# Second-table rows weighed by ScalarE and added through accumulating transposes, in a ring of seven

**Profiler page.** How to read it: one execution, slowest core, us unless ns; L and a number is a source line. 1 busy time by engine, 2 the same in 40 slices (tenths; PEclk the granted TensorE clock), 3 DMA queues, 4 the chain that set the end, 5 groups by cost and what they waited for, 6 DMA issues and landing times. The chain is left out here.

```text
span 3851.6 us, 40057 instructions
## 1 busy us (share of the span) xinstructions
PE 3243.2 (84%) x12680; PEld 1885.7 (49%) x12680; DVE 2752.6 (71%) x6292; ACT 959.3 (25%) x1957; POOL 2446.7 (64%) x2164
## 2 busy tenths in 40 slices
PE   8897597899878799788788799999888779786877
PEld 7576364555445366344465256555556335222433
DVE  1636878887688987767678986788768878745443
ACT  2421122333122223223212222233311223112211
POOL 0002455777776656767776654777877677778773
PEclk9778898999989999988789999998999999999999
DMA  5025898999999899988999989999999999999996
GB/s 183 34 77 192 284 334 300 361 351 353 378 378 410 316 346 377 358 310 325 361 365 405 357 293 332 357 344 326 378 367 366 395 353 379 409 370 339 383 397 247
DMA packets 331042, 1269.90 MB, mean 330 GB/s; under 512 B 38336, under 2 KB 39616, under 8 KB 313808
## 3 DMA queue, kind: packets, MB, share of 16 engines
q0 software_dynamic: 299520, 1090.65, 75.7%
q1 hardware_dynamic: 31312, 176.67, 11.9%
HBM read 1259.74 MB, written 7.44 MB: 329 GB/s over the span
## 5 line engine op out<-in xcount | busy, mean ns | idle before, releaser
L854 PE MATMUL Y<-GV,DIAG 128*128 128x512 f32 x3296 | 1694.8, 649 | 396.3 <-DMA GV<-in_vtab,IDX 344.1
L1040 POOL DMA_INDIRECT GU<-in_utab,IDX x1024 | 1178.6, 1151 | 575.5 <-issue 270.0
L1040 POOL DMA_INDIRECT GV<-in_vtab,IDX x1024 | 1167.9, 1140 | 531.6 <-issue 252.4
L1792 DVE SCALAR_TENSOR_TENSOR GU<-GU,X 128x1024 f32<-128x1024 f32 x1024 | 1237.8, 1224 | 335.1 <-DMA GU<-in_utab,IDX 333.4
L854 PEld LDWEIGHTS Y<-GV,DIAG 128*128 128x128 f32 x3296 | 632.5, 204 | 1224.5 <-issue 960.4
L549 PE MATMUL A<-XT,WR 128*128 128x264 f32 (+1 forms) x2496 | 586.1, 392 | 27.7 <-issue 15.4
L549 PEld LDWEIGHTS A<-XT,WR 128*128 128x128 f32 x2496 | 486.7, 196 | 154.9 <-issue 81.6
L1296 ACT ACTIVATE DIAG<-C,WGT 128x128 f32<-128x128 f32 x824 | 298.1, 391 | 511.2 <-PE Y L854 312.7
L1837 DVE SCALAR_TENSOR_TENSOR YS<-GV,WGT,YS 128x1024 f32<-128x1024 f32 x200 | 258.8, 1294 | 44.9 <-DMA GV<-in_vtab,IDX 26.6
L768 PE MATMUL D<-WR,R 96*128 96x256 f32 (+3 forms) x800 | 191.3, 397 | 20.8 <-POOL R L1014 20.8
L768 PEld LDWEIGHTS D<-WR,R 96*128 96x128 f32 (+3 forms) x800 | 142.6, 180 | 77.0 <-POOL R L1014 22.7
(11 more groups left out here) (214 smaller groups left out, 2950.7 us busy)
## 6 DMA issues: line engine op xcount, KB each, us to landing
WR<-in_wstream SPq DMA_DIRECT2D x96, 1024.0 KB, 8.0
WR<-in_wstream SPq DMA_DIRECT2D x36, 1280.0 KB, 9.4
GU<-in_utab,IDX POOLq DMA_INDIRECT x1024, 7.0
GV<-in_vtab,IDX POOLq DMA_INDIRECT x1024, 7.0
R<-in_lnp SPq DMA_DIRECT2D x14, 512.0 KB, 8.9
SS<-in_st_in SPq DMA_DIRECT2D x12, 384.0 KB, 6.3
out_st_s<-SS SPq DMA_DIRECT2D x12, 384.0 KB, 6.7
WR<-in_wstream SPq DMA_DIRECT2D x16, 256.0 KB, 6.9
```

The lines of the kernel that those rows point to most:

```text
L854: last = nc.tensor.matmul(Y[0:rows, c], scaled, GV[:, v % RV, c], start=(j == 0), stop=(j == end - 1))
L1040: pool.indirect_dma_start(ring[:, i % places, :], None, table, bass.IndirectOffsetOnAxis(ap=idx, axis=0)).then_inc(fetched[i % places], 16)
L1792: nc.vector.scalar_tensor_tensor(out=u, in0=u, scalar=1.0, in1=X[:, tile_of(g), :], op0=ALU.mult, op1=ALU.mult, accum_out=SCORE[:, g % 2, ...
```

**Old kernel.**

- three runs: 3848.83, 3856.82, 3865.52 us, median 3856.82
- span of the profiled execution (core 0): 3851.6 us
- TensorE busy: 3243.2 us (84%)
- VectorE busy: 2752.6 us (71%)
- GpSimd busy: 2446.7 us (64%)
- ScalarE busy: 959.3 us (25%)
- moved by DMA: 1269.90 MB, mean 330 GB/s
- of it in 0 to 60, 60 to 225, 225 to 600 us: at 202, 61, 243 GB/s: 12 + 10 + 91 = 113 MB
- TensorE's granted clock, 400 us stretches from 600 us on: 0.88 to 0.96 of full

**Computes.**

```python
def expert_block(args):
    xc, ec, gc = args
    act = jax.nn.gelu(jnp.einsum('thkd,td->thk', u_tab[ec], xc), approximate=False)
    return jnp.einsum('thk,thkd->td', gc * act, v_tab[ec])
...
x = layer_norm(ALPHA * x + mix, ln1_g[i], ln1_b[i])
x = layer_norm(ALPHA * x + peer_ffn(x, ...), ln2_g[i], ln2_b[i])
```

**Patch.** ScalarE multiplies every second-table row of a group by its weights, in place in GV. TensorE then transposes the row's eight blocks of 128x128 into Y with accumulation, so that Y holds the sum transposed. At the end of a group ScalarE and VectorE copy a half of Y each into YT, TensorE turns the eight blocks back into Y, and VectorE adds Y to X. VectorE adds no rows any more; the diagonals and YS are gone, and their space goes to a seventh place of GV and to YT. ScalarE works one row ahead instead of three. Two constants are cut or dropped to save space (the mask of a scan; WS8 is set to zero once and only its diagonal written), and one small tile, EF, becomes part of SEL. Decode rows are added by matmul as before.

```diff
-RU, RV = 6, 6
-NDIAG = 6
+RU, RV = 6, 7
 LAG = 24
-AHEAD = 3
+AHEAD = 1
...
             def accumulate(v):
                 kind, g, j = ROWS[v]
-                if VEC[v]:
-                    return
+                row = GV[:, v % RV, :]
                 if j == 0 and v:
                     pe.wait_ge(sems["y_read"], groups_before(v))
                 if kind == "b":
-                    pe.wait_ge(sems["diag_ready"], DIAG_NO[v] + 1)
-                    scaled, rows, end = DIAG[:, DIAG_NO[v] % NDIAG, :], 128, SLOTS
+                    pe.wait_ge(sems["v_scaled"], SCALED_NO[v])
+                    for k in range(KT):
+                        c = slice(k * 128, (k + 1) * 128)
+                        last = nc.tensor.matmul(Y[:, c], row[:, c], ident, start=(j == 0 and k % 4 == 0),
+                                                stop=(j == SLOTS - 1 and k % 4 == 3), is_transpose=True)
...
+            def turn_back(g):
+
+                for half, copied in enumerate(("yt_act", "yt_dve")):
+                    pe.wait_ge(sems[copied], g + 1)
+                    for k in range(4 * half, 4 * half + 4):
+                        c = slice(k * 128, (k + 1) * 128)
+                        last = nc.tensor.transpose(Y[:, c], YT[:, c], ident)
+                last.then_inc(sems["y_back"], 1)
...
-                if t >= LAG:
+                ended = ends_group(t - 1 - LAG)
+                if ended is not None:
+                    turn_back(ended)
+                    work.run(t)
+                if 0 <= t - LAG < NROW:
                     accumulate(t - LAG)
                 work.run(t)
...
             def fetch_v(i):
-                if i >= RV and VEC[i - RV]:
-                    pool.wait_ge(sems["v_added"], VEC_NO[i - RV])
-                elif i >= RV:
-                    pool.wait_ge(sems["v_used"], PE_NO[i - RV])
+                if i >= RV:
+                    pool.wait_ge(sems["v_used"], i - RV + 1)
                 fetch(GV, vtab, v_fetched, RV, i)
...
-            def diagonal(v):
+            def scale(v):
                 kind, g, j = ROWS[v]
-                if v not in DIAG_NO:
+                if kind != "b":
                     return
                 if j % TOPK == 0:
                     act.wait_ge(sems["w_ready"], PH * g + j // TOPK + 1)
-                k = DIAG_NO[v]
-                if k >= NDIAG:
-                    act.wait_ge(sems["v_used"], PE_NO[DIAGONALS[k - NDIAG]])
-                nc.scalar.activation(DIAG[:, k % NDIAG, :], ident, ACT.Copy, scale=WGT[:, g % 2, j:j + 1]) \
-                    .then_inc(sems["diag_ready"], 1)
...
+                act.wait_ge(v_fetched[v % RV], 16 * (v // RV + 1))
+                row = GV[:, v % RV, :]
+                nc.scalar.activation(row, row, ACT.Copy, scale=WGT[:, g % 2, j:j + 1]).then_inc(sems["v_scaled"], 1)
+
+            def copy_sum(g, v):
+
+                act.wait_ge(sems["v_used"], v + 1)
+                nc.scalar.activation(YT[:, 0:512], Y[:, 0:512], ACT.Copy).then_inc(sems["yt_act"], 1)
...
-            def add_row(v):
-
-                _, g, j = ROWS[v]
-                dve.wait_ge(sems["sum_begun"], SHARED.index(g) + 1)
-                dve.wait_ge(v_fetched[v % RV], 16 * (v // RV + 1))
-                dve.drain()
-                nc.vector.scalar_tensor_tensor(out=YS[:, :], in0=GV[:, v % RV, :], scalar=WGT[:, g % 2, j:j + 1],
-                                               in1=YS[:, :], op0=ALU.mult, op1=ALU.add).then_inc(sems["v_added"], 1)
...
+            def copy_sum(g, v):
+
+                dve.wait_ge(sems["v_used"], v + 1)
+                nc.vector.tensor_copy(YT[:, 512:1024], Y[:, 512:1024]).then_inc(sems["yt_dve"], 1)
+
+            def add_experts(g):
+
+                dve.wait_ge(sems["y_back"], g + 1)
+                x = X[:, tile_of(g), :]
+                nc.vector.scalar_tensor_tensor(out=x, in0=x, scalar=ALPHA, in1=Y[:, :], op0=ALU.mult, op1=ALU.add) \
+                    .then_inc(sems["y_read"], 1)
```

More of the change, by code:

```diff
@@ L49 @@
 for _n, _w in (("ident", 128), ("perm", 128), ("onesg", 96), ("onesh", 128), ("dmat", 512), ("cos", 520),
-               ("sin", 520), ("chunkmask", HT), ("mask16", 8), ("causal", 256), ("rqdec", 256),
-               ("rkdec", 256), ("headsel", 62), ("g128", 2), ("gam", 2), ("eye8", 64), ("eps", 1),
+               ("sin", 520), ("chunkmask", HP), ("mask16", 8), ("causal", 256), ("rqdec", 256),
+               ("rkdec", 256), ("headsel", 62), ("g128", 2), ("gam", 2), ("eps", 1),
                ("iota", 16)):
@@ L79, with ends_group @@
 STEP_AT.append(NROW)
[L80 to L106, removed]
+NTICK = NROW + LAG + 1
+def ends_group(v):
+    if not 0 <= v < NROW:
+        return None
+    kind, g, j = ROWS[v]
+    return g if kind == "b" and j == SLOTS - 1 else None
+BLOCK_ROWS = [v for v in range(NROW) if ROWS[v][0] == "b"]
+SCALED_NO = {v: k + 1 for k, v in enumerate(BLOCK_ROWS)}
 def groups_before(v):
@@ L314 @@
 rms_ready on_scaled on_ready mv_ready rstd_ready x1_ready x2_ready sg_used lb_ready small_init
-u_used v_used v_added sum_begun idx_ready top_read gate_ready gelu_ready w_ready diag_ready y_read
+u_used v_used v_scaled yt_act yt_dve y_back idx_ready top_read gate_ready gelu_ready w_ready y_read
 sample_found sample_gate sample_known sample_idx sample_gelu sample_w""".split()
@@ L339, in build @@
         GV = sb("GV", 128, RV, D)
-        DIAG = sb("DIAG", 128, NDIAG, 128)
-        YS = sb("YS", 128, D)
+        YT = sb("YT", 128, D)
         R = sb("R", 128, 16272)
@@ L397, in build @@
         SEL = sb("SEL", 128, 2, TOPK)
-        EF = sb("EF", 128, TOPK)
         SUM = sb("SUM", 128, 2)
@@ L849, in accumulate @@
                         pe.wait_ge(sems["sample_w"], g + 1)
[L850 to L855, removed]
-                last.then_inc(sems["v_used"], 1)
+                    pe.wait_ge(v_fetched[v % RV], 16 * (v // RV + 1))
+                    for half in range(2):
+                        c = slice(half * 512, (half + 1) * 512)
+                        last = nc.tensor.matmul(Y[0:NS, c], WS8[:, j, :], row[:, c], start=(j == 0),
+                                                stop=(j == NS - 1))
+                last.then_inc(sems["v_used"], 1)
+            def turn_back(g):
[5 more added lines that the diff above has]
+                last.then_inc(sems["y_back"], 1)
             pe.wait_ge(sems["consts_loaded"], 64)
@@ L1051, in fetch_u @@
                 fetch(GU, utab, u_fetched, RU, i)
-            def late(i):
-                return i >= RV and VEC[i - RV]
             def fetch_v(i):
-                if i >= RV and VEC[i - RV]:
-                    pool.wait_ge(sems["v_added"], VEC_NO[i - RV])
-                elif i >= RV:
-                    pool.wait_ge(sems["v_used"], PE_NO[i - RV])
+                if i >= RV:
+                    pool.wait_ge(sems["v_used"], i - RV + 1)
                 fetch(GV, vtab, v_fetched, RV, i)
@@ L1069, in _ @@
                     work.run(t - 1)
-                if 0 <= t - 1 + RV - LAG < NROW and late(t - 1 + RV - LAG):
-                    fetch_v(t - 1 + RV - LAG)
                 if 0 <= t + RU < NROW:
                     fetch_u(t + RU)
-                if 0 <= t + RV - LAG < NROW and not late(t + RV - LAG):
+                if 0 <= t + RV - LAG < NROW:
                     fetch_v(t + RV - LAG)
@@ L1349, in _ @@
                 gelus(t)
+                ended = ends_group(t - 1 - LAG)
+                if ended is not None:
+                    copy_sum(ended, t - 1 - LAG)
                 if 0 <= t + AHEAD - LAG < NROW:
-                    diagonal(t + AHEAD - LAG)
-                begin_sum(t)
+                    scale(t + AHEAD - LAG)
                 work.run(t)
@@ L1460, in mixer @@
                 for f in range(4):
-                    last = nc.vector.tensor_tensor_scan(Z[:, f, 0:w], const("chunkmask")[:, 0:w], Z[:, f, 0:w], 0.0,
+                    last = nc.vector.tensor_tensor_scan(Z[:, f, 0:HP], const("chunkmask"), Z[:, f, 0:HP], 0.0,
                                                         ALU.mult, ALU.add)
@@ L1747, in top @@
                 dve.drain()
-                nc.vector.scalar_tensor_tensor(out=EF[:, :], in0=SEL[:, 0], scalar=float(NKEY), in1=SEL[:, 1],
+                nc.vector.scalar_tensor_tensor(out=SEL[:, 0], in0=SEL[:, 0], scalar=float(NKEY), in1=SEL[:, 1],
                                                op0=ALU.mult, op1=ALU.add)
@@ L1751, in top @@
                 out, base = place
-                return nc.vector.tensor_scalar(out, EF[:, :], float(base), None, ALU.add)
+                return nc.vector.tensor_scalar(out, SEL[:, 0], float(base), None, ALU.add)
             def search(g, h, part):
@@ L1826, in weigh, with add_sample_experts @@
                     dve.drain()
-                    nc.vector.tensor_tensor(WS8[:, :, :], WS[:, :].unsqueeze(2).to_broadcast([128, NS, NS]),
```

(31 more changed lines are left out.)

**Effect.** Change in run time: -1.4%.

With the change the kernel takes 3801.94 us (median of four runs, 3796.65 to 3804.57), before 3856.43 us (four runs). The ratio is 0.986, 95% interval 0.9834 to 0.9886: faster by 54 us, where about 125 us were forecast.

What follows compares the result with a forecast made beforehand. The prediction took TensorE as the limit in mixer stretches, with a DMA floor of about 3605 us behind it. About half of the 247 us above that floor was to return: 3852 - 125, near 3730 us, range 3630 to 3840.

Steps and rivals of the forecast that it cites:

- TensorE bounds the mixer stretches: Where mixer matmuls stand between rows, TensorE is 94% busy, rows come free late and transfers fall to 329 GB/s.
- is off the limit as long as it runs a tick ahead: ScalarE loses 298.1 us of diagonals, gains 1024 passes of 1.05 us, net +780 us, some 45% busy, without limiting.
- the seventh place covers the wait: In the second table's ring, one more place covers the time a row now waits to be weighed; no separate size.
- the sum: Whole kernel: about half of the possible 247 us comes back, 3852 - 125, near 3730 us.
- The turning back at the group ends: At eight group ends, a few microseconds each, perhaps 25 us in all, partly hidden by the rings.
- TensorE's time per row: Second-table rows: eight transposes in about 0.9 us, 1024 rows in 0.95 to 1.15 ms, 550 to 750 us less.
- the other side: Landed rows wait for ScalarE in mixer waits and TensorE's clock falls: about 3950 us; chance of slower 0.11.
- a possible 247: Whole kernel: transfers at 385 GB/s set a floor of about 3605 us, 247 us under the profiled 3852.
- The half of the 247 us: Share expected back; the rest stays with ring order, in-order engines' waits and VectorE in the search stretches.

**Why the direction was right and the size was not.**

**The main cause.** The change makes the kernel 54 us faster (3856.43 to 3801.94 us, ratio 0.986) because a second-table row costs TensorE less: 1.33 us busy on average in place of 2.06, so that places of the ring come free sooner where mixer matmuls stand between the rows (329 to 350 GB/s from 2200 to 2600 us; the third quarter of the lookup, 256 rows of each table, took 885.0 us before and 851.4 after). GpSimd waited 217.4 us for TensorE and 61.5 us for VectorE to free a place of the second table's ring before, and 196.9 us for TensorE after. With the same eight blocks added by plain matmuls, 2.02 us a row, and all else as in the change, the kernel took 4000.94 us, 199 us more, and GpSimd waited 470.8 us for such places. The short row needs the seventh place beside it: with six places the kernel took 3837.98 us, 36 us more. The 61.5 us leave room for a share of VectorE's relief in the gain: what it is worth that VectorE adds no rows any more, and whether a seventh place would have helped the kernel before, was not measured. The gain is not more than 54 us because it pays for two things that came with it: ScalarE's pass over each row and TensorE's lower clock in the two stretches that end with decode rows.

**Right: TensorE bounds the mixer stretches.** The prediction read 94% busy and 329 GB/s there against full transfers elsewhere. Gain came in such stretches (34 us in the 256 rows above); in the 104 rows behind them, where the transfers were nearly full already (379 GB/s), there was none: 320.5 us before and 322.2 after.

**Failed: ScalarE "is off the limit as long as it runs a tick ahead", and the seventh place covers the wait.** This is the first step that failed: the sum priced ScalarE's pass over each row at nothing. The work on ScalarE was sized nearly rightly (1.14 us a row and 48% busy, forecast 1.05 and some 45%), but being half idle did not make it free. With the pass left out the kernel took 3744.88 us, 57 us less; with the pass cut to an eighth of the columns (396 ns) 3756.36 us. So its length costs most of that. The seventh place does help, the kernel with six took 3837.98 us, but it does not cover the pass: with seven places and no pass there were 57 us more to have. A row holds its place while it is weighed, and GpSimd's waits for a place that TensorE frees were 196.9 us with the pass and 136.4 without. ScalarE's other work comes later by the pass as well: VectorE's waits for results of ScalarE were 230.2 us with the pass and 167.9 without. How the cost divides between these two was not separated. The turning back at the group ends, forecast at 25 us and partly hidden, shows as 24.0 us in which TensorE waits for the copied halves; what it costs the kernel was not measured. The pass sits on the path from landing to free place, and the prediction priced it there at nothing.

The Trainium skill, in "ScalarE: Activation LUTs", section "What ACT_TABLE_LOAD costs", gives 186 ns and 0.833 ns per column for an ACTIVATE, and some 93 ns more for a scale read per partition. By these figures a pass over 1024 columns is estimated at 1.13 us; the trace agrees with 1143 ns.

**Mis-sized: TensorE's time per row.** The prediction took 0.113 us from the start of one transpose to that of the next, read in a burst at full clock, so 0.9 us for a row of eight, and 0.95 to 1.15 ms for all rows. It was 1.33 us a row and 1.36 ms in all, for two reasons. A row keeps TensorE busy until its last transpose has ended, 1.04 to 1.09 us even at the higher clock (658 of the 1024 rows took 1.0 to 1.1 us). And 306 rows took 1.8 to 2.0 us, as the clock's mean fell from 0.920 to 0.818; the forecast had taken it as before. (At a mean clock of 0.92 the 0.9 us come to 0.98, not to the 1.1 that the prediction gives; the range for all rows holds either.) Of 550 to 750 us less TensorE time 335 came.

**Foreseen as the other side, and real at a part of its size: the clock.** In the two stretches with eight decode rows each TensorE broadcasts an activation that VectorE waits for. One pass of it took 1057 ns by the median after, and 588 before. The two stretches of 32 rows that end with the decode rows took 102.9 and 88.6 us before (clock 0.90 and 0.98), 115.4 and 101.5 after (0.70 and 0.57, so mostly the lower of the two levels in the second): 25 us lost. With the second-table rows of just these stretches added by plain matmuls, twice the TensorE passes, they took 102.1 and 88.2 us at a clock of 0.98, the broadcasts 587 ns, and the kernel 3778.15 us, 24 us less. Where the transfers set the time, the lower clock hardly costs: in the 104 rows with the transfers nearly full it fell from 0.95 to 0.72 (320.5 and 322.2 us). What it costs between the mixer matmuls, where it fell from 0.93 to 0.87 in the third quarter, was not measured by itself. The prediction named low clock only as a way to 3950 us and left it out of the sum. (Half a microsecond on 256 rows is 128 us, which gives 3980.)

The Trainium skill, in "TensorE: Matmul & The Clock Gate", section "Part 4: PE-mode transpose", says that a transpose does not count as TensorE being busy in the way that a matmul does, and that the full rate does not engage for it. On the first half this case's traces agree: at the same busy time from 3200 to 3400 us (145 and 148 of 200) the granted clock was 0.63 with transposes and 0.82 with part of them as plain matmuls. On the second they differ, and the measurement decides: between mixer matmuls, from 2200 to 2600 us, transposes ran while the clock was granted at 0.93, and over the whole kernel the median transpose of a row took 273 ns, as in the kernel before's burst at full clock.

**The sum.** Forecast were 125 us of a possible 247. Measured were 54; leaving the pass out alone gave 57 more and mending the clock in the decode stretches alone 24 more. The two were not tried together, so they need not add up, and a sum near 125 would confirm nothing. The half of the 247 us had no row behind it; ScalarE's pass had one and was put at nothing.

**Weighing one row ahead** is part of the gain: at three ahead, as the diagonals were made, the kernel took 3834.73 us, 33 us more, with ScalarE waiting 1295.6 us for rows to land in place of 733.9, and VectorE 356.4 us for ScalarE in place of 230.2. A diagonal needs only weights and can be made early; weighing needs the row itself.

**What to carry to other kernels.**

An engine at half load is free only if nothing waits for it. A pass put between the landing of a tile and the release of its place lengthens every round of the ring: here 1.14 us in some 146 rounds (1024 rows in seven places), an estimate of some 167 us if nothing hid it; leaving it out gave 57. It also delays the engine's other work, so look at who waits for that. When plain matmuls are turned into transposes, look at what other TensorE work runs beside them, since it may then run at the lower clock. That costs time where others wait for it, and there plain matmuls in place of the transposes can pay, as they did here. A tile that is scaled in place can be prepared only once it has landed, so the lead of the engine that does it should be short (one row was better than three here; two was not tried).

**What the runs showed of the hardware.**

- Granted clock and busy time part ways: 0.63 at 145 of 200 us busy with transposes, 0.82 at 148 of 200 with some plain matmuls among them. With plain matmuls for all rows the mean over the kernel was 0.945 against 0.818.
- A lower clock need not cost time: with the DMA engines at a share of 0.99 the same 104 rows took 320.5 us at 0.95 and 322.2 us at 0.72.
- Transposes from 128x128 fp32 blocks add up in PSUM over 128 rows. Summed over a kernel a block took 1359.9 / 8192 = 0.166 us of TensorE, and as a plain fp32 matmul of two recorded passes 2070.7 / 8192 = 0.253 us.
- A ScalarE pass over 128x1024 took 1051 ns with a constant as its scale (before, rows of X) and 1143 ns with a scale per partition.
